# A one-core transformer block: depthwise-convolution taps and the layer norm around them, with part of the work moved to TensorE

**Profiler page.** How to read it: one execution, slowest core, us unless ns; L and a number is a source line. 1 busy time by engine, 2 the same in 40 slices (tenths; PEclk the granted TensorE clock), 3 DMA queues, 4 the chain that set the end, 5 groups by cost and what they waited for, 6 DMA issues and landing times.

```text
span 1792.3 us, 21415 instructions
## 1 busy us (share of the span) xinstructions
PE 1682.2 (94%) x7244; PEld 1355.9 (76%) x7244; DVE 896.0 (50%) x1369; ACT 588.0 (33%) x772; POOL 753.9 (42%) x354
## 2 busy tenths in 40 slices
PE   6999598899798999999998999999999899999997
PEld 4786386777666888888886878888787688888886
DVE  7999888876457534333357245171543511111114
ACT  4434442243222432222233333342333342222233
POOL 4799431454024344444444323334232253544442
PEclk8999698999898999999998999999999899999999
DMA  7431254376046455555552222222121132322321
GB/s 296 167 141 59 94 205 165 126 248 225 24 141 235 166 197 188 188 187 202 177 195 94 81 71 78 85 82 92 60 93 48 47 106 82 117 94 85 112 77 56
DMA packets 65149, 232.31 MB, mean 130 GB/s; under 512 B 7232, under 2 KB 7232, under 8 KB 64960
## 3 DMA queue, kind: packets, MB, share of 16 engines
q1 hardware_dynamic: 65088, 231.50, 37.6%
HBM read 229.38 MB, written 2.10 MB: 129 GB/s over the span
## 4 chain that ended last, share of the span: by engine, by line
issue 61%; POOL 26%; PE 2%; POOLq 1%; ACT 0%; DVE 0%; DVEq 0%
POOL w_lo L425 25%; POOL cv_y L498 1%; PE bank L1278 1%; PE bank L1279 1%; PE bank L1280 1%; POOLq L424 0%; POOLq L501 0%; ACT x L820 0%; POOL cv_y L491 0%; DVE m_buf L877 0%; PE ps_bc L1353 0%; PE ps_stat L1335 0%; PE ps_bc L1329 0%; DVE x L921 0%; ACT sq L525 0%
## 5 line engine op out<-in xcount | busy, mean ns | idle before, releaser
L425 POOL TENSOR_TENSOR w_lo<-w_raw,w_hi 128x1024 fp32r<-128x1024 f32 x272 | 662.2, 2440 | 995.0 <-ACT w_hi L516 974.7
L1278 PE MATMUL bank<-h_hi,w_hi 128*128 128x512 f32 x1344 | 531.4, 395 | 18.6 <-POOL w_lo L425 11.7
L1279 PE MATMUL bank<-h_lo,w_hi 128*128 128x512 f32 x1344 | 526.3, 392 | 0.0
L1280 PE MATMUL bank<-h_hi,w_lo 128*128 128x512 f32 x1344 | 526.2, 392 | 0.0
L516 ACT ACTIVATE w_hi<-w_raw 128x1024 fp32r<-128x1024 f32 x268 | 281.4, 1052 | 272.1 <-PE bank L1280 252.1
L1278 PEld LDWEIGHTS bank<-h_hi,w_hi 128*128 128x128 f32 x1344 | 254.4, 189 | 81.5 <-POOL w_lo L425 15.7
L1280 PEld LDWEIGHTS bank<-h_hi,w_lo 128*128 128x128 f32 x1344 | 254.2, 189 | 53.9
L1279 PEld LDWEIGHTS bank<-h_lo,w_hi 128*128 128x128 f32 x1344 | 254.4, 189 | 53.5 <-issue 1.1
L1278 PE MATMUL bank<-f_hi,w_hi 128*128 128x512 f32 x624 | 246.4, 395 | 8.7 <-POOL w_lo L425 4.0
L1279 PE MATMUL bank<-f_lo,w_hi 128*128 128x512 f32 x624 | 245.3, 393 | 0.0
L1280 PE MATMUL bank<-f_hi,w_lo 128*128 128x512 f32 x624 | 244.8, 392 | 0.0
(11 more groups left out here) (177 smaller groups left out, 1520.1 us busy)
## 6 DMA issues: line engine op xcount, KB each, us to landing
mods_ring<-w_mods_in SPq DMA_DIRECT2D x152, 512.0 KB, 5.9
w_raw<-ff_in_in SPq DMA_DIRECT2D x88, 512.0 KB, 3.3
w_raw<-ret_in SPq DMA_DIRECT2D x64, 512.0 KB, 3.3
w_raw<-ff_out_in SPq DMA_DIRECT2D x32, 512.0 KB, 3.3
w_raw<-cv_ab_in SPq DMA_DIRECT2D x16, 512.0 KB, 5.2
w_raw<-ff_tail_in SPq DMA_DIRECT2D x16, 384.0 KB, 3.1
w_raw<-cv_g_in SPq DMA_DIRECT2D x8, 512.0 KB, 3.3
w_raw<-cv_out_in SPq DMA_DIRECT2D x8, 512.0 KB, 5.3
```

Source lines behind the costliest of these rows:

```text
L425: pool.tensor_tensor(w_lo[:, s, :], w_raw[:, s, :], w_hi[:, s, :].bitcast(F32), ALU.subtract).then_inc(lo_done, 1)
L1278: pe.matmul(out, w_h, m_h, start=start, stop=False)
L1279: pe.matmul(out, w_h, m_l, start=False, stop=False)
L1280: return pe.matmul(out, w_l, m_h, start=False, stop=stop)
```

**Old kernel.**

| what | value |
|---|---|
| time, 3 runs | 1791.09 us median (1789.49 to 1798.33) |
| profiled execution | 1794.07 us, span 1792.3 us |
| busy over the span | PE 94%, DVE 50%, ACT 33%, POOL 42% |
| mean granted TensorE clock, share of full speed | 0.962 |
| DVE on the taps of chunk 0 (62 pieces of half width) | 58.95 to 83.6 us |
| DVE on taps of chunks 2 to 7 | 83.6 to 198.5 us |
| POOL on the taps of chunk 1, last add begins | 173.25 us |
| last matmul of the gate tiles begins | 166.8 us |
| full-clock pace of the weight matmuls | 0.227 us from one start to the next |
| PE busy in 170-180, 180-190, 190-200 us | 6.93, 2.55, 0.76 us |
| granted clock in 190-200, 200-210, 210-220 us | 0.50, 0.84, 0.50 |
| last matmul of `cv_out` begins / of `fr_out` begins | 269.03 / 564.61 us |
| `sum_mods` just before the last two `x` tiles, from / to: `cv_out` | 268.8 / 274.0 us |
| the same in `fr_out` | 566.4 / 571.2 us |

**Reference program.**

```python
def _conv_mixer(h, w_in, dw, db, ln_g, ln_b, w_out):
    a, b, g = jnp.split(h @ w_in, 3, axis=-1)
    y = a * jax.nn.sigmoid(b)
    y = lax.conv_general_dilated(              # depthwise, 31 taps along the tokens
        y, dw[:, None, :].astype(y.dtype), window_strides=(1,),
        padding=[(CONV_WIDTH // 2, CONV_WIDTH // 2)],
        dimension_numbers=('NWC', 'WIO', 'NWC'),
        feature_group_count=BRANCH) + db
    y = jax.nn.silu(_layernorm(y, ln_g, ln_b)) * jax.nn.silu(g)
    return y @ w_out
# around each mixer:  h = rms(x) * gain * (1 + scale) + shift ;  x = x + gate * mixer(h)
# shift, scale, gate = split(silu(c) @ w_mod + b_mod): matrix-vector products
```

**Modification.** TensorE applies taps 0 to 15 of chunks 6 and 7 as plain fp32 matmuls with 32 diagonal matrices, which come ready-made from memory (`cv_dg`, 2 MB), after the first four gate tiles; DVE does the other 15 taps, POOL none, and one add joins the two sums. The last four gate tiles run after the mean, between the steps of the layer norm, in place of the matmuls of `keep_busy`. Chunk 0 is summed by DVE at full width in two alternating sums. `sum_mods(6)` goes into the layer norm; the groups that stood before tiles 0, 2, 4, 6 of `cv_out` and `fr_out` now stand before tiles 0 to 2 (`cv_out`) or 0 to 3 (`fr_out`). `cv_out` starts its tiles in pairs. `f_lo` and `cv_dg` get places of their own behind the fixed buffers in the layout of memory.

```diff
-POOL_TAPS = 6
+PE_TAPS = 16
...
+TAPS_FIRST = TAPS + 1 + 4 * TAPS
+TAPS_LEFT = TAPS_FIRST + 2 * (TAPS - PE_TAPS)
...
+        cv_dg, = phase(("cv_dg", [P, 2, PE_TAPS, P], F32), above=0)
...
+            sp.dma_start(cv_dg[:], t["cv_dg"]).then_inc(dg_in, 16)
...
             mods(8)
+            mods(9)
             four(later("pl_v", 0), t["pl_v"], 0)
             sp.wait_ge(zl_ready, Z0["cv"] + DC)
             sp.dma_start(pl_cnt[:], t["pl_cnt"]).then_inc(cnt_in, 16)
             sp.dma_start(fr_raw, t["dft_feature"]).then_inc(fr_in, 16)
-            mods(9)
             four(later("pl_v", 1), t["pl_v"], SLOTS)
...
-            pool.wait_ge(tap_done, 2 * TAPS)
-            steps = TAPS
-            for c in (6, 7):
-                part = cv_y[:, (c - 6) * ROW:(c - 6) * ROW + T]
-                pool.wait_ge(pool_tap, TAPS)
-                pool.wait_ge(y_ready, c + 1)
-                pool.tensor_scalar(part, cv_y[:, c * ROW:c * ROW + T], vec[:, V_DW + c:V_DW + c + 1], None,
-                                   ALU.mult).then_inc(pool_tap, 1)
-                for m in range(1, POOL_TAPS):
-                    steps += 1
-                    n = product_of(c, m)
-                    pool.wait_ge(product_ready, n + 1)
-                    pool.wait_ge(pool_tap, steps)
-                    pool.tensor_tensor(part, part, (sq, diag)[n % 2][:], ALU.add).then_inc(pool_tap, 1)
-                steps += 1
...
+            def gate_tile(j):
                 wait_unit(act, "cv_g", j)
                 act.activation(cv_g[:, j, :], bank[j % SLOTS][:], ACT.Silu).then_inc(left[j % SLOTS], 1)
-                if j < SLOTS:
-                    refill("cv_g", j)
-                else:
-                    products(ACT_TAPS + 2 * j, 2)
+                refill("cv_g", j)
+
+            for j in range(SLOTS):
+                gate_tile(j)
                 if j == 1:
                     products(ACT_TAPS, 4)
                 if j == 3:
-                    products(ACT_TAPS + 4, 4)
-            products(TAPS - 2, 2)
-            products(1, POOL_TAPS - 1, 6)
-            products(1, POOL_TAPS - 1, 7)
-            for j in range(SLOTS, DC):
-                refill("cv_g", j)
+                    products(ACT_TAPS + 4, TAPS - ACT_TAPS - 4)
...
+            gate_tile(SLOTS)
+            gate_tile(SLOTS + 1)
             for c in range(DC + 1):
+                if c in (2, 5):
+                    gate_tile(SLOTS + 2 + c // 3)
...
-            def out(name, n, stat, per_unit=1, g=None, every=SLOTS):
+            def out(name, n, stat, per_unit=1, g=None, upto=2):
 
                 for j in range(DC):
-                    if g is not None and j % every == 0:
-                        sum_mods(g + j // every)
+                    if g is not None and j < upto:
+                        sum_mods(g + j)
...
+            v.wait_ge(y_ready, 1)
+            first_tap(0, 0, 0)
+            first_tap(1, 0, 1, bias=False)
+            with v.Fori(1, TAPS // 2 - 1) as i:
+                for q in range(2):
+                    v.wait_ge(tap_done, 2 * i + (q - 1))
+                    later_tap(q, 0, 2 * i + q)
+            for k in range(TAPS - 3, TAPS):
+                v.wait_ge(tap_done, k - 1)
+                later_tap(k % 2, 0, k, cv_acc[:, 0, :] if k == TAPS - 2 else None)
+            v.wait_ge(tap_done, TAPS)
+            v.tensor_tensor(cv_acc[:, 0, :], acc[0][:], cv_acc[:, 0, :], ALU.add).then_inc(tap_done, 1)
+            done = TAPS + 1
...
+                first = PE_TAPS if chunks == DVE_CHUNKS[-1] else 0
...
+            v.wait_ge(pe_taps, 1)
             for q, c in enumerate(DVE_CHUNKS[-1]):
                 v.wait_ge(tap_done, done + q - 1)
-                v.wait_ge(pool_tap, TAPS + (q + 1) * POOL_TAPS)
-                v.tensor_tensor(cv_acc[:, c, :], acc(q, T), cv_y[:, q * ROW:q * ROW + T], ALU.add).then_inc(tap_done, 1)
+                v.tensor_tensor(cv_acc[:, c, :], bank[q][:], cv_acc[:, c, :], ALU.add).then_inc(tap_done, 1)
...
+            sum_blocks(6, (0, 1))
             spread(ST["cv"])
+            sum_blocks(6, (2,))
             v.wait_ge(bc_done, ST["cv"] + 1)
...
+            sum_blocks(6, (3,))
+            end_mods(6)
+            out("cv_out", 0, "n1", g=7, upto=3)
...
-            out("fr_out", 2, "n3", g=19, every=2)
+            out("fr_out", 2, "n3", g=19, upto=4)
...
-            for b in range(2):
-                four_tiles("cv_g", SLOTS * b, h_hi, h_lo)
-
-            pe.wait_ge(tap_done, 6 * TAPS)
-            bank_ready("cv_out", 0)
-            bank_ready("cv_out", 1)
+            four_tiles("cv_g", 0, h_hi, h_lo)
+
+
+            pe.wait_ge(dg_in, 16)
+            for q, c in enumerate(DVE_CHUNKS[-1]):
+                pe.wait_ge(y_ready, c + 1)
+                bank_ready("cv_g", SLOTS + q)
+                for k in range(PE_TAPS):
+                    last = pe.matmul(bank[q][:], cv_dg[:, q, k, :], cv_y[:, c * ROW + k:c * ROW + k + T],
+                                     start=k == 0, stop=k == PE_TAPS - 1)
+            last.then_inc(pe_taps, 1)
+            bank_ready("cv_g", SLOTS + 2)
+            pe.wait_ge(tap_done, TAPS_FIRST)
             for c in (0, 2, 3, 4, 5, 1, 6, 7):
                 if c == 1:
                     pe.wait_ge(pool_tap, TAPS)
-                if c == 6:
-                    keep_busy(BUSY["conv"], bank[1])
                 if c >= 6:
-                    pe.wait_ge(tap_done, 6 * TAPS + 2 * (TAPS - POOL_TAPS) + c - 5)
-                last = pe.matmul(bank[0][:], ones[:], cv_acc[:, c, :], start=c == 0, stop=c == DC - 1)
+                    pe.wait_ge(tap_done, TAPS_LEFT + c - 5)
+                last = pe.matmul(bank[2][:], ones[:], cv_acc[:, c, :], start=c == 0, stop=c == DC - 1)
             last.then_inc(mean_done, 1)
-            keep_busy(BUSY["squares"], bank[1])
-            for c in range(DC // 2):
+
+
+            def pair_columns(c):
                 pe.wait_ge(pair_sum, c + 1)
                 columns(diag, c == 0, c == DC // 2 - 1).then_inc(stat_done if c == DC // 2 - 1 else sq_used, 1)
-                keep_busy(1, bank[1])
-            spread(ST["cv"])
-            keep_busy(BUSY["layer norm"], bank[1])
-            out("cv_out", f_hi, f_lo, z_part("cv"))
+
+            between = {5: lambda: pair_columns(0), 8: lambda: pair_columns(1), 11: lambda: pair_columns(2),
+                       14: lambda: pair_columns(3), 19: lambda: spread(ST["cv"])}
+            for s in range(SLOTS):
+                unit_ready("cv_g", SLOTS + s)
+                bank_ready("cv_g", SLOTS + s)
+                if s == 2:
+                    pe.wait_ge(centered, DC)
+                for k in range(DC):
+                    last = tile(s, k, h_hi, h_lo, DC)
+                    if k == DC - 1:
+                        last.then_inc(unit_used, 1)
+                    if DC * s + k + 1 in between:
+                        between[DC * s + k + 1]()
+            out("cv_out", f_hi, f_lo, z_part("cv"), together=2)
...
+    taps = a["cv_dw"][0][:PE_TAPS].reshape(PE_TAPS, DC, P)
+    dg = np.zeros((P, 2, PE_TAPS, P), np.float32)
+    for q, c in enumerate(DVE_CHUNKS[-1]):
+        dg[np.arange(P), q, :, np.arange(P)] = taps[:, c].T
+    out["cv_dg"] = dg
```

More of the change, by code:

```diff
@@ L80, with sums_before @@
 BY_VECTOR = 2
[L83 to L94, removed]
+def sums_before(m):
+    return max(m - 1, 1)
 def starts(parts):
@@ L175, in build_program @@
         f_hi = sb("f_hi", [P, 8, T], F32R)
-        f_lo = sb("f_lo", [P, 8, T], F32R)
         sq = sb("sq", [P, T])
@@ L194, in build_program, with phase @@
         sign = sb("sign", [P, 2])
-        def phase(*parts):
+        def phase(*parts, above=8 * T):
             with ExitStack() as s:
+                if above:
+                    s.enter_context(nc.sbuf_tensor(f"above_{parts[0][0]}", [P, above], F32))
                 return [s.enter_context(nc.sbuf_tensor(n, shape, dt)) for n, shape, dt in parts]
+        f_lo, = phase(("f_lo", [P, 8, T], F32R), above=0)
+        cv_dg, = phase(("cv_dg", [P, 2, PE_TAPS, P], F32), above=0)
         mods_ring, = phase(("mods_ring", [P, SLOTS, UNIT], F32))
@@ L253, in build_program @@
         pool_tap = sem("pool_tap")
+        dg_in, pe_taps = sem("dg_in"), sem("pe_taps")
         product_ready = sem("product_ready")
@@ L616, in _, with products @@
             act.wait_ge(y_ready, DC)
-            def products(k, n, c=1):
+            def products(k, n):
                 for m in range(k, k + n):
-                    act.wait_ge(pool_tap, sums_before(c, m))
-                    if (c, m) == (1, ACT_TAPS):
+                    act.wait_ge(pool_tap, sums_before(m))
+                    if m == ACT_TAPS:
                         act.wait_ge(product_ready, ACT_TAPS - 1)
-                    act.activation((sq, diag)[product_of(c, m) % 2][:], cv_y[:, c * ROW + m:c * ROW + m + T], ACT.Copy,
-                                   scale=vec[:, V_DW + DC * m + c:V_DW + DC * m + c + 1]).then_inc(product_ready, 1)
```

(62 more changed lines are left out.)

**Predicted.** DVE's taps, then the serial layer norm, set the start of `cv_out`; after the change TensorE's own work was to bound this stretch. Terms -10.5 - 4 - 5 + 2 = -17.5 us gave 1774 us, 8 in 10 between 1764 and 1785.

**Effect.** New time over old: 0.9961, so close to no change.

| | median | lowest to highest | ratio to before (95% interval) |
|---|---|---|---|
| before, 12 runs | 1789.42 us | 1786.40 to 1798.33 | |
| after, 12 runs | 1782.61 us | 1778.99 to 1786.46 | 0.9961 (0.9948 to 0.9975) |

The change makes the kernel 0.39% faster, about 7 us; 17.5 us was forecast. The profiled execution of after took 1782.46 us (span 1780.7), within 0.2 us of its median; that of before took 1794.07 us, 4.7 us above its own. So the two traces differ by 11.6 us, which is more than the change brings.

What follows compares the result with a forecast made beforehand.

Steps and rivals of the forecast that it cites:

- DVE loses 20 taps of two chunks, 13.2 us: End of the convolution: 20 taps of chunks 6 and 7, 0.66 us each, leave DVE's row, 13.2 us.
- Full-width sums of chunk 0 bring another 3.5 us: Convolution on DVE: chunk 0 summed at full width takes 21 us against 24.6 before, another 3.5 us.
- The diagonal matmuls fit into TensorE's idle time, 28.5 us: Convolution: 32 plain fp32 matmuls, 28.5 us, run from about 145 to 174 us and end before DVE, off the path.
- `cv_out` starts 10.5 us sooner, at 215 us, bound by TensorE's own gate tiles: Layer norm: gate tiles behind the mean bound the stretch on TensorE; `cv_out` starts at about 215 us, 10.5 us earlier.
- The ends of `cv_out` and `fr_out` bring 4 and 5 us: Statistics behind both projections: waits of 6.75 and 8.32 us shrink to 2.5 to 3 us, saving 4 and 5 us.
- 2 us of new stalls, as weights wait behind crowded groups: Projections: groups in successive tiles delay the weights that ACT refills behind each tile, costing 2 us.
- The rival: Late diagonals or starved weights and banks, plus a slow clock through the gate tiles: about 1794 us; slower had 0.04.

**Why the prediction was wrong.**

It named 1774 us with a range from 1764 to 1785 and a gain of 17.5 us; the median was 1782.61 us, 7 us (0.39%) below before. The range held the time, the size of the gain was wrong, and "faster by over 0.5%" with a chance of 0.86 did not come true.

**Main cause: the change also moved a buffer, and that slowed 1872 matmuls that it does not touch.** This is the step of the prediction that failed: its sum had no term for the move of `f_lo` and so put it at nothing. `f_lo`, the low part of an operand of all output projections, was moved behind the constants so that the diagonals could share its bytes, and came to lie 32 bytes off the 512-byte steps at which the other operands of these matmuls lie. The starts of the matmuls with it went from 226.8 to 231.7 ns apart. 1872 times 4.9 ns is 9.2 us. With `f_lo` put back, and the diagonals with it, the kernel took 1775.49 us, ratio 0.9908 instead of 0.9961: 9.5 us better by the ratios (their two intervals together allow some 5 to 14 us), 7.1 us by the medians, and within 2 us of the forecast. Moving `f_lo` alone by 32 or 64 bytes in the old kernel made that slower, ratios 1.0021 and 1.0054. The traces say the same: after was 20.0 us ahead of before at the start of the first feed-forward part and 11.6 us at the end, and from the norm behind `fr_out` to the last norm it took 1210.4 us, before 1203.1, and after with `f_lo` put back 1203.7.

That the rest of the sum comes out near the forecast is partly luck, for its terms were off in both directions:

- *DVE loses 20 taps of two chunks, 13.2 us*: right. Centring began 13.1 us sooner.
- *Full-width sums of chunk 0 bring another 3.5 us*: wrong, nothing came of it. Chunk 0 did end 3.4 us sooner, but DVE then waited 3.39 us for POOL to make the next chunks' input; before, DVE was late enough never to see that wait. This wait sat hidden right behind the saved work.
- *The diagonal matmuls fit into TensorE's idle time, 28.5 us*: right, 27.64 us, and they ended at 173 us while DVE worked until 186.7.
- *`cv_out` starts 10.5 us sooner, at 215 us, bound by TensorE's own gate tiles*: right in kind, as TensorE was busy for 19.7 of the 20 us from 205 to 225, but too large. In the traces it started at 217.4 us instead of 225.5, 2.4 us later than forecast, as centring had begun at 191.6 us and not at 188, and 225.5 was itself at the slow end: in seven kernels whose convolution was unchanged it started at 220.6 to 225.5 us. In the old layer norm the granted clock varied from run to run between 205 and 225 us of the span, with a mean of 0.66 in the profile of before (start at 225.5) and 0.99 in that of the kernel with only the modulation groups moved (start at 220.8); after, it was 1.00. With the convolution and gate part alone (and `f_lo` in place) the kernel gained 5 to 7 us (0.9961, 0.9945 to 0.9978).
- *The ends of `cv_out` and `fr_out` bring 4 and 5 us*: right in kind, about half of the size. From the last matmul of `cv_out` to the first of the next part it took 17.1 us before and 9.9 after, behind `fr_out` 18.6 and 10.0: 7.2 and 8.6 us. The sum kept 2.5 to 3 us of each wait, for the last tile's own work on DVE. Almost none of it is left: 0.0 and 0.37 us in place of 6.75 and 8.32, since with no group ahead of them the additions to `ssum` end almost as soon as the last matmuls do (553.97 us behind `fr_out`, where the last matmul starts at 553.26). From the first statistics matmul to the first of the next part little changed, 9.91 us before and 9.64 after behind `cv_out`, 9.92 and 9.27 behind `fr_out`, though the column matmuls take 0.95 to 1.05 us instead of 1.87: waits of 0.27 to 1.43 us for ACT and DVE now show between them. So 6.9 and 8.0 us came from the wait, and only 0.3 and 0.6 us from what follows it, the faster clock included. The Trainium skill (TensorE: Matmul & The Clock Gate, What's actually happening) states that the share of clock pulses granted follows how busy the engine was recently; the rows agree, 1.87 us behind a wait of 8.32 us and 1.05 us behind one of 0.37.
- *2 us of new stalls, as weights wait behind crowded groups*: too small. From its first to its last matmul `cv_out` took 43.5 us before and 48.0 after, `fr_out` 46.6 and 47.8: 5.7 us in all. With `f_lo` put back both still take 47.7 us, so most of it is not the pace.
- The rival, in which late diagonals and starved weights eat the whole gain, did not come about.

In the pair of traces these terms come to 8.1 + 7.2 + 8.6 - 5.7 = 18.2 of the 20.0 us by which after is ahead at the first feed-forward part; what is missing at the end is given back behind it.

With the modulation groups moved alone the kernel took 1776.67 us, ratio 0.9918 (0.9897 to 0.9939). The larger part of the gain is therefore not in the convolution on TensorE but in where a few DVE sums stand, and the two parts do not quite add: 0.9918 and 0.9961 alone, 0.9908 together.

**What to carry to other kernels.**

A change that adds or moves a buffer changes the addresses of all behind it; in this kernel it paid to keep the operands of the same matmul at multiples of 512 bytes from each other (smaller steps tried: 32, 64 and 128). Look in the groups of untouched stages for a mean that moved by a few ns, since thousands of matmuls carry it. When a wait of TensorE is to go, ask what of it will be left from the other engine's remaining work; the slow clock behind it is a smaller matter when the same stretch is held by other engines as well (0.3 to 0.6 us here). Before work is taken off a chain, look at when the input of the next step is ready.

**What was not expected of the hardware.**

- Matmuls of 128x128 by 128x512 in a stream started 226.8 ns apart with their operands at offsets of 0 modulo 512 bytes, and 230.7 to 232.0 ns apart at 32, 64 or 128. The whole triple of high and low matmuls slowed, the two that do not read `f_lo` as well (229.4 and 231.7 ns, beside 233.9 for the one that does). The Trainium skill (SBUF — State Buffer, A bandwidth-pool intuition that's wrong) states that the moving operand and the weight load read through independent ports and that operations slow each other only by structural stalls. By that one would not look for an effect of the relative address. The runs show one, worth 2% of the pace, and the measurement decides; whether the two reads meet, no run here shows.
- The same offset lies in another stage of the kernel before: the matmuls of `f_hi` and `f_lo` with `v_hi` and `v_lo` as weights, whose buffers lie 32 bytes off, start 233.2 ns apart. There `f_hi` and `f_lo` lie at 0 from each other, which speaks for the offset against the weights. In after `f_lo` lies at 0 from these weights, and the three groups start 231.5 ns apart, the one that reads `f_lo` 229.2. This stage was not changed by itself.
- Copies of one unchanged stage, the old layer norm, took up to 5 us more or less from kernel to kernel with the granted clock; a profile pair can differ by that much with no cause in the code.
